# A hybrid layer's chunk loop: paired products, the softmax weights in the gate, decay rows spread by DMA and capped on GpSimd

### What is the reference?

```python
def hybrid_layer(x, ...):
    q, k, v, z_attn, z_ssm, xbc, dt_raw = jnp.split(proj, IN_SPLITS_2, axis=-1)
    attn = sliding_window_attention(q, k, v, sinks) * jax.nn.silu(z_attn)
    ...
    y = ssd_chunked(xs, dt, a, bm, cm)

# sliding_window_attention
    m = jnp.maximum(scores.max(axis=-1, keepdims=True), sink)
    p = jnp.exp(scores - m)
    probs = (p / (p.sum(axis=-1, keepdims=True) + jnp.exp(sink - m))).astype(v.dtype)
    out = jnp.einsum("bnkgqs,bnskd->bnqkgd", probs, vb)

# ssd_chunked
    a_cs = jnp.moveaxis(jnp.cumsum(dtc * a.reshape(G, HG), axis=2), 2, -1)
    cb = jnp.einsum("bclgn,bcsgn->bcgls", cc, bc)
    y_diag = jnp.einsum("bcgls,bcghls,bcsghp->bclghp", cb, exp_segsum(a_cs), xdt)
    decay_to_end = jnp.exp(a_cs[..., -1:] - a_cs)
    states = jnp.einsum("bclgn,bcghl,bclghp->bcghpn", bc, decay_to_end, xdt)
    # prev: the states carried from chunk to chunk
    y_off = jnp.einsum("bclgn,bcghpn,bcghl->bclghp", cc, prev, jnp.exp(a_cs))
    return (y_diag + y_off)
```

### Which lines change?

TensorE gives the products of the two heads of a pair turn by turn, to different rows or columns of its array, and no longer spreads the decays. GpSimd writes the cumulated rates to a scratch tensor in device memory, reads back eight heads' rows for all 128 partitions into `A` by DMA, and makes the capped exponents of each head with one instruction; ScalarE takes the exponentials from there. The softmax denominators are spread by TensorE (`win_spread`) and multiplied into the gate (`win_even`). The first chunk has no product with the carried state, and the last chunk makes none. The copies `xC` and `bC` are gone. The end of a chunk (`pair_end`) stands behind the first query tile of the next one.

```diff
+        self.A = at("A", 100, [P, 8, P])
...
+    for L in range(2):
+        e.wait_ge(*s["decay"](L))
+        e.dma_start(m.ins["decays"][L], m.acF[0:16, :]).then_inc(*s["rates"].add(L))
+        e.wait_ge(*s["rates"](L))
+        for c in range(NT):
+            for g in range(2):
+                if c or g:
+                    e.wait_ge(*s["exped"]("decays", L, c if g else c - 1, 1 - g))
+                e.dma_start(m.A[:, :, :], m.ins["decays"][L, 8 * g:8 * g + 8, c * P:(c + 1) * P].partition_broadcast(P)).then_inc(
+                    *s["rates_spread"].add(L, c, g))
+                if c or g:
+                    e.wait_ge(*s["chunk"]("y", L, c if g else c - 1, 1 - g))
+                else:
+                    e.wait_ge(*s["moved"]("dt", L))
+                e.wait_ge(*s["rates_spread"](L, c, g))
+                for h in range(8):
+                    hd = c * 16 + g * 8 + h
+                    i = e.tensor_scalar(m.MX[:, h, :], m.A[:, h, :], m.TM[:, 1, hd:hd + 1], 0.0, ALU.subtract, ALU.min)
+                i.then_inc(*s["capped"].add(L, c, g))
 
...
-        def win_logits(c, t, hh):
-            half = slice(64 * hh, 64 * hh + 64)
+        def win_logits(c, t):
             e.wait_ge(*s["copied"]("qw", L, c, t))
             for q in (1, 2, 3, 0):
+                for hh in range(2):
+                    half = slice(64 * hh, 64 * hh + 64)
+                    b, c0, n = 2 + 2 * hh + WIN_AT[q] // T, WIN_AT[q] % T, 256 if q else P
+                    if c0 == 0:
+                        free(b)
+                    w = mm(psum[b][:, c0:c0 + n], m.qW[half, t, q * P:(q + 1) * P],
+                           m.kW[half, t, (q + 1) * P - n:(q + 1) * P], c0 == 0, True)
...
+        def win_spread(c, t):
+            b = m.bank["win", L, c, t] = next_bank()
+            e.wait_ge(*s["step"]("winweight", L, c, t))
+            free(b)
             for q in range(NT):
+                for hh in range(2):
+                    z = 12 * (2 * t + hh) + 4 + q
+                    w = mm(psum[b][64 * hh:64 * hh + 64, q * P:(q + 1) * P], m.ST[:, z:z + 1].to_broadcast([P, 64]),
+                           m.IDENT, q == 0, True)
+            w.then_inc(*s["spread"].add("win", L, c, t))
+            emptied[b] = s["evened"]("win", L, c, t)
+        def win_values(c, t):
+            e.wait_ge(*s["copied"]("pwt", L, c, t, 0, 3))
+            e.wait_ge(*s["copied"]("pwt", L, c, t, 1, 5))
+            free(6)
+            for q in range(NT):
+                for back in range(2 if q else 1):
+                    for hh in range(2):
+                        at = (q - 1) * 256 + P if back else q * 256
+                        w = mm(psum[6][64 * hh:64 * hh + 64, q * P:(q + 1) * P],
+                               m.vW[:, q - back, t * P + 64 * hh:t * P + 64 * hh + 64], m.PWT[hh][:, at:at + P],
+                               q == 0, back == 1 or q == 0)
+            w.then_inc(*s["values"].add("win", L, c, t))
+            emptied[6] = s["gated"]("win", L, c, t)
...
-        def chunk_decays(c, g):
-            ck = slice(c * P, (c + 1) * P)
-            for h4 in range(2):
-                b = 5 + h4
-                free(b)
-                for h in range(4):
-                    hd = g * 8 + h4 * 4 + h
-                    pick = m.ONEHOT[:, hd:hd + 1].to_broadcast([16, P])
-                    mm(psum[b][:, h * P:(h + 1) * P], pick, m.ACH[:, ck], h == 0, False)
-                    w = mm(psum[b][:, h * P:(h + 1) * P], pick, m.ACL[:, ck], False, True)
-                w.then_inc(*s["chunk"].add("a", L, c, g, h4))
-                emptied[b] = s["exped"]("cex", L, c, g, h4)
...
         def chunk_out(c, g):
             e.wait_ge(*s["chunked"]("mx", L, c, g))
-            if c or g:
-                e.wait_ge(*s["chunked"]("pv", L, c if g else c - 1, 1 - g))
             free(7)
             for h in range(8):
                 hd = g * 8 + h
                 o = psum[7][64 * (h % 2):64 * (h % 2) + 64, (h // 2) * P:(h // 2 + 1) * P]
-                mm(o, m.PV[:, hd * 64:(hd + 1) * 64], m.CEX[:, h, :], h < 2, False)
-                w = mm(o, m.XDT[:, hd * 64:(hd + 1) * 64], m.MX[:, h, :], False, True)
+                if c:
+                    mm(o, m.PV[:, hd * 64:(hd + 1) * 64], m.CEX[:, h, :], h < 2, False)
+                w = mm(o, m.XDT[:, hd * 64:(hd + 1) * 64], m.MX[:, h, :], h < 2 and c == 0, True)
             w.then_inc(*s["chunk"].add("y", L, c, g))
             emptied[7] = s["chunked"]("y", L, c, g)
+        def pair_end(c):
+            win_spread(c, 1)
+            win_values(c, 1)
+            chunk_out(c, 1)
         for c in range(NT):
             win_query(c, 0)
+            if c:
+                pair_end(c - 1)
+            else:
+                e.wait_ge(*s["step"]("conv", L, 11))
             chunk_begin(c)
-            win_logits(c, 0, 0)
+            chunk_x(c, 0)
+            win_logits(c, 0)
+            chunk_x(c, 1)
             win_query(c, 1)
-            win_logits(c, 0, 1)
-            chunk_decays(c, 0)
+            if c:
+                chunk_state(c - 1, 1)
             zb = next_bank()
             gate_half(c, 0, 0, zb)
-            win_turn(c, 0, 0)
-            chunk_state(c, 0)
+            win_turn(c, 0)
             gate_half(c, 0, 1, zb)
-            win_values(c, 0, 0)
-            win_turn(c, 0, 1)
-            win_logits(c, 1, 0)
+            win_logits(c, 1)
+            win_values(c, 0)
             chunk_out(c, 0)
-            win_values(c, 0, 1)
-            win_logits(c, 1, 1)
-            chunk_decays(c, 1)
             zb = next_bank()
             gate_half(c, 1, 0, zb)
-            win_turn(c, 1, 0)
-            chunk_state(c, 1)
+            win_spread(c, 0)
+            place["tile"] += 1
+            chunk_state(c, 0)
             gate_half(c, 1, 1, zb)
-            win_values(c, 1, 0)
-            win_turn(c, 1, 1)
-            chunk_out(c, 1)
-            win_values(c, 1, 1)
+            win_turn(c, 1)
...
         def chunk_exponents(c, g):
-            for h4 in range(2):
-                e.wait_ge(*s["step"]("decays", L, c, g, h4))
-                e.activation(m.CEX[:, 4 * h4:4 * h4 + 4, :], m.psum[5 + h4][:, :].rearrange("p (h l) -> p h l", h=4),
-                             ACT.Exp).then_inc(*s["exped"].add("cex", L, c, g, h4))
-            e.wait_ge(*s["step"]("capped", L, c, g))
-            e.activation(m.MX[:, :, :], m.MX[:, :, :], ACT.Exp).then_inc(*s["exped"].add("mx", L, c, g))
+            if c or g:
+                e.wait_ge(*s["chunk"]("y", L, c if g else c - 1, 1 - g))
+            e.wait_ge(*s["rates_spread"](L, c, g))
+            if c:
+                e.activation(m.CEX[:, :, :], m.A[:, :, :], ACT.Exp)
+            e.wait_ge(*s["capped"](L, c, g))
+            e.activation(m.MX[:, :, :], m.MX[:, :, :], ACT.Exp).then_inc(*s["exped"].add("decays", L, c, g))
...
-        def win_normalise(c, t, hh):
-            z = 12 * hh
...
-            for q in range(NT):
-                pw = m.PW[hh][:, WIN_AT[q]:WIN_AT[q] + (256 if q else P)]
-                i = e.tensor_scalar(pw, pw, den[:, q:q + 1], None, ALU.mult, ALU.bypass)
-            i.then_inc(*s["evened"].add("win", L, c, t, hh))
+        def win_weights(c, t):
+            pair = ST[:, 24 * t:24 * t + 24].rearrange("p (h a) -> p h a", h=2)
+            den = pair[:, :, 4:8]
+            e.wait_ge(*s["exped"]("win", L, c, t, 1))
+            e.tensor_tensor(den, den, pair[:, :, 8:12], ALU.add).then_inc(*step("windens", L, c, t))
+            after("windens", L, c, t)
+            e.reciprocal(den, den).then_inc(*step("winweight", L, c, t))
         def chunk_decays(c, g):
             at = c * 16 + g * 8
...
-            for h4 in range(2):
-                e.wait_ge(*s["chunk"]("a", L, c, g, h4))
-                e.tensor_tensor(m.MX[:, 4 * h4:4 * h4 + 4, :], m.psum[5 + h4][:, :].rearrange("p (h l) -> p h l", h=4),
-                                over(m.TM[:, 1, at + 4 * h4:at + 4 * h4 + 4], 4, P), ALU.subtract).then_inc(
...
-            e.tensor_scalar(m.MX[:, :, :], m.MX[:, :, :], 0.0, None, ALU.min, ALU.bypass).then_inc(*step("capped", L, c, g))
...
+            e.wait_ge(*s["exped"]("decays", L, c, g))
+            e.wait_ge(*s["chunked"]("cbt", L, c))
+            i = e.tensor_tensor(m.MX[:, :, :], m.MX[:, :, :], m.CBT[:, g:g + 1, :].to_broadcast([P, 8, P]), ALU.mult)
+            if c:
+                i = e.tensor_tensor(m.CEX[:, :, :], m.CEX[:, :, :],
+                                    m.cF[:, g:g + 1, c * P:(c + 1) * P].to_broadcast([P, 8, P]), ALU.mult)
+            i.then_inc(*s["chunked"].add("mx", L, c, g))
+            if c < NT - 1:
+                e.wait_ge(*s["chunked"]("xdt", L, c, g))
+                if c or g:
+                    e.wait_ge(*s["chunk"]("state", L, c if g else c - 1, 1 - g))
+                e.tensor_tensor(by_head(m.XDD[:, :]), by_head(m.XDT[:, g * T:(g + 1) * T]),
```

(200 more changed lines are left out.)

58 lines of the change are left out of this document (10 added, 48 removed).

### What did one profiled run look like?

One profiled execution on the slowest core, in us unless ns is written; L12 is line 12 of the kernel. 1 busy time (PEld: TensorE's weight loads), 2 busy tenths in 40 slices (PEclk: granted clock), 3 DMA queues, 4 the chain that ended last, 5 costly groups with the idle time before them and its releaser, 6 DMA issues.

```text
span 1905.2 us, 21436 instructions
## 1 busy us (share of the span) xinstructions
PE 1764.3 (93%) x8472; PEld 1425.6 (75%) x8472; DVE 1164.9 (61%) x1992; ACT 686.8 (36%) x1234; POOL 0.3 (0%) x5
## 2 busy tenths in 40 slices
PE   7898889999889999999899999999979899999995
PEld 6576558788678888888677877887857688788784
DVE  4689673457576555422775677756367677765634
ACT  4322332254442222222343444433234244443411
POOL 0000000000000000000000000000000000000000
PEclk9889999999989999999998999999979999999997
DMA  5312112233212232333221111122213111111211
GB/s 194 111 45 89 34 45 88 100 100 100 67 66 88 90 100 99 111 108 102 67 93 62 34 34 45 36 76 92 96 36 109 56 45 37 42 45 56 85 60 44
DMA packets 41460, 142.22 MB, mean 75 GB/s; under 512 B 4624, under 2 KB 6800, under 8 KB 41232
## 3 DMA queue, kind: packets, MB, share of 16 engines
q1 hardware_dynamic: 36288, 132.14, 20.9%
q10 hardware_dynamic: 5072, 8.71, 1.3%
HBM read 137.16 MB, written 3.67 MB: 74 GB/s over the span
## 4 chain that ended last, share of the span: by engine, by line
PE 77%; DVE 17%; ACT 4%; issue 2%; DMA 1%; ACTq 0%; DVEq 0%
PE bank L240 21%; PE bank L245 20%; PE bank L243 20%; PE bank L284 13%; DVE WL L1166 3%; PE bank L288 2%; DVE SC L1301 2%; DVE T L1299 1%; DVE XS L1180 1%; ACT WH L750 1%; DVE ACV L1180 1%; DVE PW L1180 1%; DVE SUMS L1198 0%; DMA CON<-con_dram 0%; DVE ST L1679 0%
## 5 line engine op out<-in xcount | busy, mean ns | idle before, releaser
L240 PE MATMUL bank<-AH,WH 128*128 128x512 f32 (+1 forms) x1368 | 563.9, 412 | 39.8 <-ACT AH L757 14.1
L243 PE MATMUL bank<-AH,WL 128*128 128x512 f32 (+1 forms) x1368 | 547.8, 400 | 0.0
L245 PE MATMUL bank<-AL,WH 128*128 128x512 f32 (+1 forms) x1368 | 523.6, 400 | 0.0
L1166 DVE TENSOR_TENSOR WL<-RAW,WH 128x1024 fp32r<-128x1024 f32 x252 | 307.0, 1221 | 159.4 <-ACT WH L750 159.4
L240 PEld LDWEIGHTS bank<-AH,WH 128*128 128x128 f32 (+1 forms) x1368 | 264.2, 193 | 110.5 <-ACT AH L757 16.2
L750 ACT ACTIVATE WH<-RAW 128x1024 fp32r<-128x1024 f32 x252 | 264.0, 1051 | 187.8 <-PE bank L240 187.6
L243 PEld LDWEIGHTS bank<-AH,WL 128*128 128x128 f32 (+1 forms) x1368 | 264.8, 194 | 59.8 <-issue 4.3
L245 PEld LDWEIGHTS bank<-AL,WH 128*128 128x128 f32 (+1 forms) x1368 | 263.8, 193 | 59.9
L240 PE MATMUL bank<-OH,WH 128*128 128x512 f32 x256 | 102.5, 400 | 8.3 <-DVE TCV L1180 3.8
L243 PE MATMUL bank<-OH,WL 128*128 128x512 f32 x256 | 100.8, 394 | 0.0
L1068 ACT ACTIVATE PW<-PW,ST 128x256 f32<-128x256 f32 (+1 forms) x128 | 60.2, 471 | 112.0 <-DVE ST L1682 112.0
(11 more groups left out here) (266 smaller groups left out, 2322.0 us busy)
## 6 DMA issues: line engine op xcount, KB each, us to landing
RAW<-ws_dram SPq DMA_DIRECT2D x252, 512.0 KB, 3.3
X<-x_dram ACTq DMA_DIRECT2D x8, 256.0 KB, 10.0
out_dram<-X ACTq DMA_DIRECT2D x8, 256.0 KB, 2.0
bias_rows<-ROW ACTq DMA_DIRECT2D x8, 192.0 KB, 1.9
STRIP<-bias_rows ACTq DMA_DIRECT2D x1, 1024.0 KB, 5.4
memX<-mem_dram ACTq DMA_DIRECT2D x1, 1024.0 KB, 4.9
CON<-con_dram ACTq DMA_DIRECT2D x1, 680.0 KB, 9.0
LPARS<-lpar_dram ACTq DMA_DIRECT2D x1, 110.0 KB, 11.5
```

The lines of the kernel that those rows point to most:

```text
L240: w = e.matmul(o, wh, hi(k), start=k == 0, stop=False, skip_group_check=True)
L243: w = e.matmul(o, wl, hi(k), start=False, stop=False, skip_group_check=True)
L245: w = e.matmul(o, wh, lo(k), start=False, stop=k == nk - 1, skip_group_check=True)
L1166: e.tensor_tensor(m.WL[:, j, :], m.RAW[:, j, :], m.WH[:, j, :].bitcast(F32), ALU.subtract).then_inc(*s["unit_split"].add(u))
```

### How fast was the old version?

| | us |
|---|---|
| median of three runs | 1903.56 (1899.82 to 1906.57) |
| the profiled execution: time | 1906.72 |
| the profiled execution: span | 1905.2 |
| PE busy | 1764.3 (93%) |
| DVE busy | 1164.9 (61%) |
| ACT busy | 686.8 (36%) |
| POOL busy | 0.3 |
| chain that ended last | PE 77%, DVE 17%, ACT 4% |

### What happened to the run time?

Run time went down by 5.6%.

The changed kernel takes 1795.95 us (median of four runs, 1792.74 to 1796.63) against 1901.69 us before: a ratio of 0.9437, 95% interval 0.9414 to 0.9461. That is 105.7 us less, where the forecast had 73.1 less and a range whose fast end was 1798 us.

The account below looks back on a forecast made before the run. The prediction took TensorE to set the pace of the chunk loop; its terms, 30.9 + 25.9 + 27.4 + 3.7 - 14.8 = 73.1 us less, led to 1828 us, with a range of 1798 to 1862 us.

Parts of the forecast that it names:

- TensorE sets the pace of the chunk loop: Chunk loop: PE busy 51.5 of 54 us a chunk, so time goes where PE instructions go.
- the one-hot products of the decays: On PE, 16 times in the two layers: taking them off saves 1.93 us each, 30.9 us in all.
- The second head of a pair becomes free when its products go to the other half of the array: Scores and values of a head pair: the second head's run overlaps the first's, saving 27.4 and 25.9 us.
- the 27 and 26 of their terms: Savings forecast from pairing heads: 27.4 us for scores if row halves overlap, 25.9 us for products with the values.
- The 2.5 us in which PE stands in each chunk remain: Chunk loop: PE's standing time of 2.5 us per chunk was expected to remain about as it was.
- terms put at nothing: Per chunk, transposes and state products with the waits ahead of them, and the rest: forecast change 0.
- The strongest way to slower, 28 us of GpSimd's work in each half chunk: GpSimd's row spread and eight instructions need 28 us per half chunk against 27: about 1920 us; chance of slower 0.07.
- the spreading of the denominators: On PE, 16 added instructions of the paired kind, 0.93 us, 16 times: a cost of 14.8 us.

### Where the forecast held, and the step that failed

The kernel became 105.7 us faster (1901.69 to 1795.95 us), and 73.1 us were forecast, with a range of 1798 to 1862 us. (The 1903.56 us then known less 73.1 are 1830.5; the forecast said 1828.)

- **TensorE sets the pace of the chunk loop: right.** PE was busy for 51.2 of 53.66 us in a chunk before and for 41.36 of 41.36 after. Putting the one-hot products of the decays back on TensorE, read by nobody, cost 30.3 us, where 30.9 had been forecast for their removal.
- **The second head of a pair becomes free when its products go to the other half of the array: right.** Two heads' scores took 3.42 us in two pieces before and 1.71 turn by turn. Scores and values together went from 13.41 to 6.54 us a chunk, 6.87 us less against a forecast of 6.66. Given one head after the other again, the scores cost 16.8 us and the values 16.0, less than the 27 and 26 of their terms, because that order leaves part of the overlap: the second head's scores still started 0.98 us into the first head's 1.71. So the runs show some 16 us of each term, and the rest of it is read from the traces. The Trainium skill's page "TensorEngine Tiling (Array Packing)", section "Key Properties", says that tiles of the array work independently; the trace agrees, with two heads in the 1.71 us of one.
- **The 2.5 us in which PE stands in each chunk remain: wrong, and the main cause of the miss.** They went altogether, and so did something that the forecast did not see. In five of the eight chunk stretches of before (four chunks in each of two layers) the loss was not a wait but a granted clock of 0.93 to 0.95, at the same length of about 54 us. With the state product alone moved behind the next half of the gate's tile, so that TensorE no longer waited there, the kernel stayed at 1900.53 us, as the clock now fell in nearly every chunk. With the one-hot products also moved away from the second head's scores, both were gone, a chunk took 51.5 us at a clock of 1.00, and the kernel took 1883.62 us for 1902.46: 18.8 us from order alone. The changed kernel has no piece of scores and one-hot products. When one was put back (the one-hot products, and behind them the scores one head after the other), the clock fell again in five of the eight chunks, and 18.1 us came on top of the two edits' own cost.
- **The rest of the miss, some 14 us, is terms put at nothing; it is read from the traces and was not tried.** Against the kernel before with both losses gone, whose loops took 455.42 us, the changed one's 367.72 us are 87.7 less, and 73.1 were in the sum. Two transposes in one piece save 0.37 us, twice a chunk: 5.9 us in eight chunks. The 0.67 us of waiting left in a chunk: 5.3 us. The last chunk's state products, left out of the sum, at 0.57 us each: 2.3 us.
- **The strongest way to slower, 28 us of GpSimd's work in each half chunk: did not come near.** GpSimd was busy for 13.69 us in a chunk of 41.36, so 6.8 us in each half; one instruction took 0.70 us and the spread of the rows 5.8 us, and TensorE showed no wait in the loops. How far GpSimd's work could grow before TensorE waits was not tried.

The main cause of the measured outcome is TensorE's occupied time in the loop: the pairs and the one-hot products, less the spreading of the denominators, took 8.79 us off each of eight chunks, some 70 of the 106 us, and some 19 us more are a wait, or in its place a slower clock, that the new order no longer has. Why the clock fell in some chunks of before and not in others stays open.

### What carries over to other kernels?

Where an engine paces a loop, its waits are not a fixed remainder: a change that reorders the work takes them away or makes new ones, so price each with its releaser. Read the granted clock of every stretch beside the idle time, since a stretch with a wait and one with a slower clock can have the same length, and removing the wait alone then buys nothing. Products that use half the array belong next to others that use the other half: two heads' scores took 3.42 us apart, 2.68 one behind the other in one piece and 1.71 turn by turn. An experiment that undoes only the order therefore does not price the whole overlap.

### What did the runs show of the hardware that was not expected?

- In the kernel before with the state product moved later, the granted clock fell to 0.50 for some 3 us with PE busy all the time, some 1.5 us behind one head's scores (64 rows) and 16-row products in one piece; with half of a dense tile between the two (chunks of 51.5 us) it stayed at 1.00. The Trainium skill's page "TensorE: Matmul & The Clock Gate", section "HAM oscillation — how this bites in real kernels", tells of the clock falling over waits for data. Here it fell without a wait, and the stretches of the kernel before with PE standing 2.46 us, at most 0.94 us at a time, held 1.00; the measurement decides.
- Matmuls on the other half of the array started among earlier ones of the program. With the values given one head after the other, output products (`CEX`) started at 1088.34 and 1088.50 us between values (`PWT`) at 1088.44 and 1088.55. With the scores given so, the second head's started 0.98 us into the first head's 1.71 us.
- GpSimd's subtract and minimum, one instruction on 128x128 elements, took 0.70 us, about what VectorE took for the minimum alone on eight times as many before (0.69 us for 128x1024).
